# The last differential-attention layer's q, k and v projections as three products of rounded-type parts

## The diff under test

In layer 3 alone, each float32 operand of the q, k and v projections is split into a high part, which ScalarE writes by a copy into the rounded type, and a rest, which VectorE writes as the difference. TensorE forms high x high, rest x high and high x rest into the same bank. The input is split once into `hx`; weights are split by half slab (128 columns of all 8 chunks) into four buffers `wx`, one or two tiles ahead of use: even and odd q/k tiles have a buffer each, v has two. ScalarE takes the modulation of five of the eight chunks, and the first tile's products follow the chunks as they are ready. A slab slot is given back when its last half is split rather than when its products are done. Room comes from closing `ada_slab` ahead of layer 3 and from letting `o`, the squares, `raw`, `sq`, `kc` and `kout` share places. In later stages two semaphore pairs are merged into others; that part, and `...` elsewhere, is left out here.

```diff
-        ada_slab = sb("ada_slab", ADA_SLOTS, KT, SLAB)
...
+        EXACT = 2 * KT * TOK + 4 * 2 * KT * P
...
-            if g >= SLOTS:
+            if g - SLOTS in split_after:
+                sp.wait_ge(split_ready, split_after[g - SLOTS])
+            elif g >= SLOTS:
                 sp.wait_ge(run_done, run_after[g - SLOTS])
             sp.dma_start(slab[:, g % SLOTS], src(u)).then_inc(slab_ready[g % SLOTS], 16)
...
+        ada_scope = ExitStack()
+        ada_slab = ada_scope.enter_context(nc.sbuf_tensor("ada_slab", [P, ADA_SLOTS, KT, SLAB], F32))
...
-        def da(layer, following, room):
+        def da(layer, following, room, parts=None):
             j = layer // 3
+            exact = parts is not None
             c = Carve(room)
-            q, k, v, o = c(KT, TOK), c(KT, TOK + PAST), c(TT + 1, D), c(KT, TOK)
-            raw, sq, rinv, turn = c(2, TOK), c(2, TOK), c(2, TOK), c(2, LAT)
-            kc, kout = c(D), c(D)
-            probs, pr, prT = c(2, 2, TOK), c(2, TOK), c(2, TOK)
+            q, k, v = c(KT, TOK), c(KT, TOK + PAST), c(TT + 1, D)
+            o, squares = (hT, q) if exact else (c(KT, TOK), hT)
+            work = c(4 * TOK)
+            raw, sq = (work[:, n * 2 * TOK:(n + 1) * 2 * TOK].rearrange("p (a t) -> p a t", a=2) for n in range(2))
+            rinv, turn = c(2, TOK), c(2, LAT)
+            pflat = c(4 * TOK)
+            probs = pflat.rearrange("p (a b t) -> p a b t", a=2, b=2)
+            kc, kout = (pflat[:, 0:D], work[:, 0:D]) if exact else (c(D), c(D))
+            pr, prT = c(2, TOK), c(2, TOK)
             osq, oinv = c(2, TOK), c(2, TOK)
             neg, total, inv = c(2, 4), c(2, 2), c(2, 2)
-            mod_rows = c(SLAB)
+            if exact:
+                x = Carve(parts)
+                hx, wx = x(2, KT, TOK), x(4, 2, KT, P)
+            else:
+                mod_rows = c(SLAB)
             name, wo = f"qkv{layer}", f"wo{layer}"
...
+            sb, hb = base("split_ready"), base("h_split")
+            def splits_at(s):
+                h, part = divmod(s, 3)
+                if not exact or h >= KT:
+                    return []
+                out = [("v", h // 2, part)] if h % 2 == 0 and part < 2 else []
+                return out + ([("qk", 2 * h + 1 + part)] if part and h + 1 < KT else [])
+            ORDER = [("qk", 0), ("qk", 1)] + [t for s in range(3 * KT) for t in splits_at(s)]
+            def split_of(*tile):
+                return ORDER.index(tile) + 1
+            if exact:
+                for p in range(KT // 2):
+                    for part, tile in enumerate((("qk", 4 * p + 2), ("qk", 4 * p + 3), ("v", p, 1))):
+                        split_after[start + 3 * p + part] = sb + split_of(*tile)
+            def tile_at(tile):
+                if tile[0] == "qk":
+                    h, part = divmod(tile[1], 2)
+                    return start + 3 * (h // 2) + part, h % 2, tile[1] % 2
+                return start + 3 * tile[1] + 2, tile[2], 2 + tile[2]
+            def act_high(act, tile):
+                u, half, b = tile_at(tile)
+                act.wait_ge(slab_ready[u % SLOTS], 16 * (u // SLOTS + 1))
+                if tile[0] == "qk" and tile[1] >= 2:
+                    act.wait_ge(run_done, runs + run_of(*divmod(tile[1] - 2, 2)))
+                if tile[0] == "v" and tile[1]:
+                    act.wait_ge(run_done, runs + run_of(2 * tile[1] - 1, 2))
+                nc.scalar.activation(wx[:, b, 0], slab[:, u % SLOTS, :, half * P:(half + 1) * P], ACT.Copy)\
+                    .then_inc(sem("hi_ready"), 1)
+            def dve_rest(dve, tile):
+                u, half, b = tile_at(tile)
+                dve.wait_ge(sem("hi_ready"), sb + split_of(*tile))
+                nc.vector.tensor_tensor(wx[:, b, 1], slab[:, u % SLOTS, :, half * P:(half + 1) * P], wx[:, b, 0].bitcast(F32),
+                                        ALU.subtract).then_inc(split_ready, 1)
+            THREE = ((0, 0), (1, 0), (0, 1))
+            def pe_first(pe):
+                def high(a, kk):
+                    nc.tensor.matmul(bank(PROJ, TOK), wx[:, 0, a, kk], hx[:, 0, kk], start=kk == 0 and a == 0, stop=False)
+                for kk in range(KT):
+                    pe.wait_ge(sem("h_hi"), hb + kk + 1)
+                    high(0, kk)
+                    if kk == SECOND:
+                        pe.wait_ge(split_ready, sb + 1)
+                    for m in range(kk + 1) if kk == SECOND else (kk,) if kk > SECOND else ():
+                        high(1, m)
+                for kk in range(KT):
+                    pe.wait_ge(sem("h_split"), hb + kk + 1)
+                    mm = nc.tensor.matmul(bank(PROJ, TOK), wx[:, 0, 0, kk], hx[:, 1, kk], start=False, stop=kk == KT - 1)
+                mm.then_inc(run_done, 1)
+            SECOND, BY_ACT = 3, 5
...
+                if exact and e == 0:
+                    if ks[0] == 0:
+                        pe_first(pe)
+                    return
                 if ks[0] == 0:
-                    if h % 2 == 0:
+                    if exact:
+                        pe.wait_ge(split_ready, sb + split_of("qk", e))
+                    elif h % 2 == 0:
                         has_slab(pe, u)
                     wait(pe, "acc_taken", run_of(h, part) - 1)
                 for kk in ks:
+                    if exact:
+                        for n, (a, b) in enumerate(THREE):
+                            mm = nc.tensor.matmul(bank(PROJ, TOK), wx[:, e % 2, a, kk], hx[:, b, kk],
+                                                  start=kk == 0 and n == 0, stop=kk == KT - 1 and n == 2)
+                        continue
                     if e == 0:
                         has_h(pe, kk)
                     at = (h % 2) * P
...
-                    if t == 0:
+                    if t == 0 and exact:
+                        pe.wait_ge(split_ready, sb + split_of("v", h // 2, 1))
+                    elif t == 0:
                         has_slab(pe, u)
                     wait(pe, "acc_taken", run_of(h, 2, t % 2) - 1)
                 for kk in ks:
+                    if exact:
+                        for n, (a, b) in enumerate(THREE):
+                            mm = nc.tensor.matmul(bank(PROJ, 2, P), hx[:, b, kk, t * P:(t + 1) * P], wx[:, 2:4, a, kk],
+                                                  start=kk == 0 and n == 0, stop=kk == KT - 1 and n == 2)
+                        continue
                     mm = nc.tensor.matmul(bank(PROJ, SLAB), hT[:, kk, t * P:(t + 1) * P], slab[:, u % SLOTS, kk],
...
-                    sum_pe(pe, hT)
+                    sum_pe(pe, squares)
...
                     norm_std(act, layer)
+                    if exact:
+                        act_high(act, ("qk", 0))
+                        act.wait_ge(sem("mod_ready"), 2 * (layer + 1))
+                        for kk in range(KT + 1):
+                            if kk < BY_ACT:
+                                act.wait_ge(sem("xn_ready"), base("h_ready") + kk + 1)
+                                for g, t in GROUPS:
+                                    ins = nc.scalar.activation(hT[:, kk, t], hT[:, kk, t], ACT.Identity,
+                                                               scale=mod[:, layer, KT + kk, g:g + 1],
+                                                               bias=mod[:, layer, kk, g:g + 1])
+                                ins.then_inc(sem("h_ready"), 1)
+                            if kk:
+                                act.wait_ge(sem("h_ready"), base("h_ready") + kk)
+                                nc.scalar.activation(hx[:, 0, kk - 1], hT[:, kk - 1], ACT.Copy).then_inc(sem("h_hi"), 1)
+                        act_high(act, ("qk", 1))
                     for s in range(LAST + 1):
                         h, part = divmod(s, 3)
+                        for tile in splits_at(s):
+                            act_high(act, tile)
...
-                    norm_dve(dve, link, layer, 0)
+                    if exact:
+                        def rest(kk):
+                            dve.wait_ge(sem("h_hi"), hb + kk + 1)
+                            nc.vector.tensor_tensor(hx[:, 1, kk], hT[:, kk], hx[:, 0, kk].bitcast(F32), ALU.subtract)\
+                                .then_inc(sem("h_split"), 1)
+                        dve.wait_ge(sem("std_ready"), base("sum_done"))
+                        dve.wait_ge(sem("mod_ready"), 2 * (layer + 1))
+                        for kk in range(KT):
+                            if kk == 4:
+                                dve_rest(dve, ("qk", 0))
+                            nc.vector.tensor_tensor(hT[:, kk], xT[:, kk], rstd[:, :], ALU.mult).then_inc(sem("xn_ready"), 1)
+                        for kk in range(3):
+                            rest(kk)
+                        for kk in range(BY_ACT, KT):
+                            dve.wait_ge(sem("xn_ready"), base("h_ready") + kk + 1)
```

(48 more changed lines are left out.)

## The program it belongs to

```python
def da_project(h, p):
    b, t, _ = h.shape
    q, k, v = jnp.split(h @ p['wqkv'], 3, axis=-1)        # wqkv is 1024 x 3072, float32
    q = rms_norm(q.reshape(b, t, DA_HEADS, 2, DA_HEAD_DIM), p['q_norm'])
    k = rms_norm(k.reshape(b, t, DA_HEADS, 2, DA_HEAD_DIM), p['k_norm'])
    v = v.reshape(b, t, DA_HEADS, 2 * DA_HEAD_DIM)
    return q, k, v
...
        s = jnp.einsum('bqhmd,bshmd->bhmqs', qb, k).astype(f32) * scale
        pr = jax.nn.softmax(s, axis=-1)
        pr = pr[:, :, 0] - lam * pr[:, :, 1]
        return jnp.einsum('bhqs,bshe->bqhe', pr, v).astype(v.dtype)
...
        h_ctx = adaln(x_ctx, sh_m_c, sc_m_c)              # rms_norm(x) * (1 + scale) + shift
```

## Where the time went without the edit

| What | Value |
|---|---|
| Median of three runs | 2608.77 us |
| The profiled execution's own time | 2609.19 us |
| Its span in the trace | 2607.4 us |
| TensorE matmul busy (PE) | 2422.6 us, 93% of the span |
| VectorE busy (DVE) | 1101.9 us, 42% |
| ScalarE busy (ACT) | 908.4 us, 35% |
| Mean granted TensorE clock | 0.979 of full speed |
| Attention of layer 3 in the trace | about 2056 to 2292 us |

### Profiler output for the unedited kernel

How to read it: one execution, slowest core, us unless ns; L and a number is a source line. 1 busy time by engine, 2 the same in 40 slices (tenths; PEclk the granted TensorE clock), 3 DMA queues, 4 the chain that set the end, 5 groups by cost and what they waited for, 6 DMA issues and landing times. The chain is left out here.

```text
span 2607.4 us, 51561 instructions
## 1 busy us (share of the span) xinstructions
PE 2422.6 (93%) x21796; PEld 1956.1 (75%) x21796; DVE 1101.9 (42%) x2039; ACT 908.4 (35%) x1687; POOL 333.6 (13%) x317
## 2 busy tenths in 40 slices
PE   4999889998898989998899999989999999989999
PEld 2566579997576777776699985459999755569998
DVE  2333343333504656763344443534333334434444
ACT  1344343332213444442333323533333234433332
POOL 0000011012003333431111120001111100011111
PEclk7999999999999999999999999999999999999999
DMA  7533266655121312222333331126665222134441
GB/s 268 181 127 113 96 197 196 196 190 163 55 97 58 102 57 62 70 76 69 113 128 120 123 101 57 45 84 207 209 205 184 95 65 81 57 105 129 129 129 57
DMA packets 310247, 312.76 MB, mean 120 GB/s; under 512 B 14306, under 2 KB 308012, under 8 KB 309932
## 3 DMA queue, kind: packets, MB, share of 16 engines
q1 hardware_dynamic: 302784, 304.09, 36.6%
q10 hardware_dynamic: 7276, 5.95, 0.7%
HBM read 305.55 MB, written 4.46 MB: 119 GB/s over the span
## 5 line engine op out<-in xcount | busy, mean ns | idle before, releaser
L654 PE MATMUL psum<-parts 128*128 128x384 f32 x5376 | 947.6, 335 | 0.0
L654 PEld LDWEIGHTS psum<-parts 128*128 128x128 f32 x5376 | 929.9, 188 | 19.8 <-issue 7.4
L780 DVE TENSOR_TENSOR parts<-slab,parts 128x2048 fp32r<-128x2048 f32 x128 | 293.4, 2292 | 180.8 <-ACT parts L718 180.6
L718 ACT ACTIVATE parts<-slab 128x2048 fp32r<-128x2048 f32 x128 | 244.8, 1912 | 351.9 <-PE psum L654 351.9
L458 DVE SCALAR_TENSOR_TENSOR xT<-psum,mod,xT 128x128 f32<-128x128 f32 x320 | 117.9, 412 | 371.4 <-PE psum L654 252.7
L770 POOL TENSOR_TENSOR parts<-room_mlp,parts 128x384 fp32r<-128x384 f32 x128 | 130.1, 1016 | 924.1 <-DVE room_mlp L790 924.1
L958 PE MATMUL psum<-hT,slab 128*128 128x384 f32 x512 | 185.0, 505 | 10.3 <-DVE hT L440 8.8
L790 DVE TENSOR_TENSOR room_mlp<-hT 128x384 f32<-128x384 f32 x128 | 74.3, 580 | 233.6 <-ACT hT L723 233.6
L723 ACT ACTIVATE hT<-psum 128x384 f32<-128x384 f32 x128 | 63.0, 492 | 314.4 <-PE psum L654 230.9
L958 PEld LDWEIGHTS psum<-hT,slab 128*128 128x128 f32 x512 | 94.1, 193 | 81.4 <-issue 23.4
L394 POOL TENSOR_TENSOR hT<-hT 128x384 f32<-128x384 f32 x36 | 46.3, 1286 | 836.8 <-ACT hT L377 836.1
(11 more groups left out here) (293 smaller groups left out, 3264.9 us busy)
## 6 DMA issues: line engine op xcount, KB each, us to landing
slab<-in_mlp_w SPq DMA_DIRECT2D x128, 1024.0 KB, 5.3
ada_slab<-in_ada_w SPq DMA_DIRECT2D x72, 1024.0 KB, 7.5
slab<-in_da_wqkv SPq DMA_DIRECT2D x24, 1024.0 KB, 5.5
slab<-in_ada_w SPq DMA_DIRECT2D x24, 1024.0 KB, 7.3
slab<-in_rwkv_wrkv SPq DMA_DIRECT2D x12, 1024.0 KB, 5.2
slab<-in_da_wo SPq DMA_DIRECT2D x8, 1024.0 KB, 5.2
slab<-in_swa_wqkv SPq DMA_DIRECT2D x6, 1024.0 KB, 5.1
slab<-in_rwkv_wo SPq DMA_DIRECT2D x4, 1024.0 KB, 7.6
```

The lines of the kernel that those rows point to most:

```text
L654: mm = nc.tensor.matmul(out, x(a), y(b), start=first and n == 0, stop=last and n == 2)
L718: nc.scalar.activation(w[:, r % 2, 0], slab[:, g % SLOTS], ACT.Copy).then_inc(sem("hi_ready"), 1)
L780: nc.vector.tensor_tensor(w[:, r % 2, 1], slab[:, (start + r) % SLOTS], w[:, r % 2, 0].bitcast(F32), ALU.subtract).then_inc(split_ready, 1)
```

## On the chip

Run time went down by 0.55%.

The changed kernel took 2593.90 us (median of five runs, 2592.70 to 2596.49) against 2608.25 us before (five runs, 2605.78 to 2613.31): a ratio of 0.9945, 95% interval 0.9933 to 0.9956, so 14.4 us or 0.55% faster. The forecast was 2594 us.

A forecast was written before the change was run, and what follows sets the result against it. TensorE was taken to have little slack in layer 3's attention, waiting mainly for ScalarE's copy out of the one projection bank. 26 - 2 - 7 - 2 = 15 us saved gave 2594 us, range 2585 to 2605.

The forecast's parts named there:

- 26 us of work less: Layer 3's q, k and v projections: TensorE's work after the start falls by some 26 us.
- 2 lost at the start: First two tiles: VectorE, already pacing the first, also writes the rests, so nothing is saved and 2 us are lost.
- 7 turned into waiting: Slots that norm a tile: the second part's saving, about 0.6 us, becomes waiting in some 12 slots, 7 us.
- 2 for delays: Weight splits early in a slot, beside TensorE's first part: mostly hidden, with 2 us for delays.
- The saving per q or k tile: Three rounded products (0.537 us) replace a float32 one (0.720); a tile of 8 saves 1.47 us, 14 tiles 20.5 us.
- The v products: Float32 v product 0.475 us, three rounded ones 0.36 to 0.45; 96 save 2 to 11 us, taken as 6.
- The chain: Norming slots: head sum through root, norm, maximum and exponentials to the copy, for which TensorE already waits 1.06 us.
- The splits of the weights: 24 splits, each 0.95 us on ScalarE and 1.15 us on VectorE, early in a slot and mostly hidden.
- The forecast's way to a slower kernel: Splits inside the chain in every slot: 50 us added against 26 saved, about 2633 us; chance of slower 0.05.
- The second tile: Layer 3's projections: counted with the first tile as saving nothing; the two together lose 2 us.

## Looking back

### Why the time came out where it was forecast, and which steps of it were wrong

**The main cause.** In layer 3's projections a float32 product, two TensorE records, became three rounded-type products of one record each. TensorE had little slack there, so most of the work saved became time saved: 20.9 us less of TensorE's work (q and k after the first tile 84.4 to 70.5 us, v 45.6 to 38.6) made the stage 10.5 us shorter (262.76 to 252.25 us), and with that layer alone put back to float32 the stage took 262.81 us again. The other 4 us or so of the measured 14.4 are not from the products: with layer 3 back in float32 and the rest of the diff kept, the kernel still took 2604.0 us against 2608.3. The diff moved one weight buffer to another address, and with that move alone the old kernel took 2604.5 us against 2609.4 (by the ratio of the runs 3.4 us, with an interval of 0.5 to 6.3).

So the total, 2593.9 us against a forecast of 2594, is closer than its parts. The forecast was 26 us of work less, 2 lost at the start, 7 turned into waiting and 2 for delays: 15. The runs show 20.9 less, 3.8 at the start, 3.2 into waiting, 3.4 lost to the clock, 5.0 gained elsewhere: 15.5, against 15.3 between the two traces' spans. That the total agrees is luck: the stage alone gave 10.5 us, and a gain that was no term of the forecast filled the gap.

**The saving per q or k tile was mis-sized: forecast 1.47 us, measured 0.93.** The forecast set a float32 record at 0.360 us and a rounded one at 0.179, and took both means for paces. A mean holds more than the pace, because a run of products costs something once, whatever its length. Runs of different length tell the two apart. Before the change, a run of 72 float32 records and the two runs of a q or k tile (five chunks, then three):

```profile
2296.00 23.39 PE L1041 MATMUL psum<-room,slab 128*128 128x384 f32 x72
2117.24 3.46 PE L958 MATMUL psum<-hT,slab 128*128 128x384 f32 x10
2122.23 2.20 PE L958 MATMUL psum<-hT,slab 128*128 128x384 f32 x6
```

The MLP's run of 48 rounded records before the change, and the two runs of a tile after it:

```profile
2028.13 8.59 PE L654 MATMUL psum<-parts 128*128 128x384 f32 x48
```

```profile
2105.28 2.85 PE L1042 MATMUL psum<-parts_da 128*128 128x384 f32 x15
2108.82 1.83 PE L1042 MATMUL psum<-parts_da 128*128 128x384 f32 x9
```

From the longest and the middle run of each type, a float32 record costs (23.39 - 3.46) / 62 = 0.321 us and a rounded one (8.59 - 2.85) / 33 = 0.174. What is left over is about 0.25 us a run for both types. (The ends of products are modelled in the trace, so this part may lie in the model as well as in the engine.) A tile is two runs with either type, so that part cancels, and the saving is 16 x 0.321 - 24 x 0.174 = 0.96 us; by the runs shown it is 5.66 - 4.68 = 0.98, by the groups (84.4 - 70.5) / 15 = 0.93. The float32 mean of 0.360 was too high because it came from these short runs, and because it held the first tile, where TensorE waited for VectorE (7.75 us for 16 records; without that tile the mean is 0.352). The rounded mean of 0.179 came from runs of 48, where the cost of a run hardly shows; in the tiles it is 70.5 / 360 = 0.196. In all, 20.5 us were forecast for 14 tiles, and 15 tiles gave 13.9.

The Trainium skill says, under "FP8 and Floating Point Precision", section "TensorE Precision Notes", that a true float32 product is four passes through the array. The traces show somewhat less than four times the time: 2 x 0.321 = 0.642 us for a float32 product is 3.7 times the 0.174 us of a rounded one. So three rounded products in place of one float32 product save 19% of a long run here, and not a quarter.

**The v products were sized right.** Forecast were 0.12 to 0.15 us a product of 256 columns and 6 us in all; measured were 38.6 / 288 = 0.134 us and 7.0 us.

**The waiting was forecast too large: 9 us with the delays, measured 3 to 4.** The chain was named rightly: head sum, root, norm, maximum, exponentials, then ScalarE's copy that frees the projection bank. TensorE's waits for those copies grew from 7.0 to 9.6 us and from 5.5 to 6.7. But the second part of a slot shortened by 2.20 - 1.83 = 0.37 us there, not by 0.6, the same mis-sized pace. The chain holds back more as the work shrinks: with one of the three products left out of every tile but the first, 31.2 us less work made the stage 18.0 us shorter, and TensorE's idle time in the slots grew by 8.1 us. A part of the 13.2 us that do not show is the clock, which fell twice in the slots of that run.

**The splits of the weights were expected mostly hidden, and are hidden after the first tile.** They put 24.7 us on ScalarE and 28.9 on VectorE, 1.05 and 1.22 us each instead of the 0.95 and 1.15 of the forecast. With 20 of the 24 cut to an eighth, TensorE's waits stayed as they were (9.7, 6.7 and 2.4 us) and the last v product began 187.1 us into the stage instead of 187.2. The forecast's way to a slower kernel, splits inside the chain of every slot, did not happen: they run early in the slot, beside TensorE's first part or just behind it.

**The start costs 3.8 us, not 2, and the clock was no step of the forecast.** The first tile needs the modulated input, its high part and its rest, so TensorE now has single products with gaps between them. The granted clock fell while TensorE stood idle for 5.5 us and was 0.50, which is 1.2 GHz, from 2058 to 2066 us; in this stretch 13 records took 4.53 us. With fillers that kept TensorE busy the clock stayed at 1.00 (2.4 GHz), the same 13 took 2.93 us and the tile ended 1.6 us sooner. So 1.6 of the 3.8 us go with the clock. The other 2.2 stay with the clock at 1.00, so they belong to the longer chain through ScalarE and VectorE; which step of it sets them was not taken apart. In the kernel before, the clock fell too (0.57 and 0.58 from 2062 to 2066 us), but there TensorE's last weights were loaded at 2068.93 us, right behind VectorE's last piece of the input at 2068.88, so VectorE and not the clock set the end. The second tile, for which the forecast counted no saving, saved 0.6 us (3.46 + 2.10 became 2.87 + 2.05). The Trainium skill's page "TensorE: Matmul & The Clock Gate", in Part 1, says that activity releases the throttle and that idleness brings it back; the fillers' run agrees.

**The clock also took 3.4 us behind the projections.** The stretch from the last v product to the next norm took 65.0 us instead of 61.6, with 3.1 us more of TensorE's busy time and a mean clock of 0.95. In a run of the same product schedule with smaller splits it took 61.8 us at 1.00. What decides whether an execution gets these dips stays open. Behind the projections there were two in the changed kernel, two with one product left out, one with the fillers, none with the small splits and none in the four traces with float32 products. The other executions of the changed kernel were not traced, so the 3.4 us are those of one execution.

**The gain from the moved buffer was missed.** The forecast read the diff's allocation as a matter of room. The modulation weights stream into that buffer at 384 to 386 GB/s in six kernels with the new place, and at 348 GB/s in two with the old one. In the eight traces the norm of layer 1 starts at 648.4 and 650.0 us with the old place and at 643.2 to 645.8 with the new one, so what the place gives is won by then: 5.1 us between the kernel before and the changed one.

### What to carry to other kernels

Size a swap of product types by runs as they are issued: take the pace of each type from two runs of different length, add what a run costs once, and do not set a mean of short runs against a mean of long ones. Leave out of the mean what another engine paced. Work put on engines with gaps was free here because it ran beside the bound engine's products; check that by shrinking it and comparing waits. When a total matches its forecast, still compare when the changed stage starts and how long it lasts in both traces: here a moved buffer made up for what the work was over-estimated by.

### What the runs showed of the hardware that had not been expected

The rate of the transfers into a buffer went with the buffer's place. Rows of 1 KB arrived at 348 GB/s in `ada_slab` at its old place and at 386 at the new one, 11% apart. By the sizes of the tensors in between, the move is 5920 bytes on in each partition, which is 32 bytes more than a multiple of 256. `slab` is 32768 bytes long and lies right ahead of the old place, so it starts at the same distance from a multiple of 256 as the old `ada_slab`; it was not moved and filled at 348 GB/s in the changed kernel too, between stretches at 384 and 386 into the moved buffer. That fits a start to which the transfers are sensitive, but no run moved a buffer by less, so that the alignment, and not the place otherwise, is the reason is not shown. The Trainium skill's page "DMA: Bandwidth & Descriptors", section "How a descriptor splits into AXI transactions", says that a transaction can read less than 256 bytes but must begin at a multiple of 256, so that a piece which starts elsewhere costs extra. No run here shows whether that is what tells these two places apart.

Layer 1's stretch, which no kernel changed, took 621.1 and 621.4 us in two of the eight traces and 624.0 to 625.4 in the others. Differences of 3 us between whole times are no evidence about one stage.
